# Cross attention: two output slabs issued ahead of the value slabs, two query turns inside the query product

### What is the reference?

```python
def cross_attention(h, mk, mv, wq, wo):
    n, t, _ = h.shape
    q = (h @ wq).reshape(n, t, X_HEADS, X_HEAD_DIM)                       # 4 heads of 256
    s = jnp.einsum('nqhd,nkhd->nhqk', q, mk).astype(jnp.float32) * (X_HEAD_DIM ** -0.5)
    p = jax.nn.softmax(s, axis=-1).astype(mv.dtype)
    o = jnp.einsum('nhqk,nkhd->nqhd', p, mv).reshape(n, t, X_HEADS * X_HEAD_DIM)
    return o @ wo
...
        mk, mv = memory_kv(mem_prompt, wx_k[l], wx_v[l])
        xp = xp + cross_attention(rms_norm(xp, norm_mem_g[l]), mk, mv, wx_q[l], wx_o[l])
        xs = xs + cross_attention(rms_norm(xs, norm_mem_g[l]), cache_mem_k[l].astype(xs.dtype),
                                  cache_mem_v[l].astype(xs.dtype), wx_q[l], wx_o[l])
```

### What was edited?

The two output-weight slabs with buffers of their own are issued ahead of slab v0, and ahead of v0's own wait, instead of between k4's wait and k4; their wait (the query product's last tile done) stays. Turns 0 and 1 of the prompt queries, which need only the first half of the columns, go between the two halves of the contraction of the query product's second column chunk; ScalarE copies them out before that chunk's evictions. Turns 2 and 3 wait for the second prompt tile only, the sample turns for the third; the prompt scores wait for `qTx` 3 and no longer for `qTs` 1, whose wait goes to the first sample scores. No arithmetic changes.

```diff
@@ -229,10 +229,12 @@
         product(("out", l), 2, NT, "v")
         norm(3 * l + 1, range(NT - 1))
         first_chunk(("q", l), 3 * l + 1)
+        for j in range(2):
+            wide(("qTx", l, j), "a")
         for t in range(NT):
             jobs.append((("q", l, 1, t), (3 * (big[0] % 2) + t,), "a"))
         big[0] += 1
-        for j in range(4):
+        for j in range(2, 4):
             wide(("qTx", l, j), "a")
         for j in range(2):
             wide(("qTs", l, j), "a")
@@ -1020,19 +1022,19 @@
                 if at_layer <= s < at_layer + R and s % R < len(half_ffn.slots):
 
                     half_ffn.wait_split(sp, half_ffn.n - 1, len(half_ffn.slabs) - len(half_ffn.slots) + s % R)
+                if how == "mem" and name == "cache_mem_v" and where[1] == 0:
+                    l = where[0]
+                    wait_filled(sp, "q", l, 1, NT - 1)
+                    src = a["wx_o"][l].rearrange("(k p) n -> p k n", p=P)
+                    for g in range(2):
+                        sp.dma_start(w_raw(l, 4 + g).rearrange("p (k n) -> p k n", k=4),
+                                     src[:, 4 * g:4 * g + 4, 0:512]).then_inc(s_wown[g], 16)
                 if s >= R:
                     key = SLABS[s - R][3]
                     if key[0] == "split":
                         sp.wait_ge(s_wsplit, 8 * key[1] + key[2] + 1)
                     else:
                         wait_filled(sp, *key)
-                if how == "mem" and name == "cache_mem_k" and where[1] == 4:
-                    l = where[0]
-                    wait_filled(sp, "q", l, 1, NT - 1)
-                    src = a["wx_o"][l].rearrange("(k p) n -> p k n", p=P)
-                    for g in range(2):
-                        sp.dma_start(w_raw(l, 4 + g).rearrange("p (k n) -> p k n", k=4),
-                                     src[:, 4 * g:4 * g + 4, 0:512]).then_inc(s_wown[g], 16)
                 base = ring[:, (s % R) * SLAB:(s % R + 1) * SLAB]
                 if how == "rows":
                     l, k0, nk, c0, w = where
@@ -1573,21 +1575,36 @@
                             norm(3 * l + 1, (t + 1,))
                         ins = split_tile(b, hT_parts, 4 * g, wt[g], t)
                     end(ins, "q", l, 0, t)
-                split_product(("q", l), l, 2, hT_parts, 1)
-                wait_emptied(pe, "q", l, 1, 2)
-                for j in range(4):
+
+                def turn_queries(j):
                     b = begin("qTx", l, j)
                     for k in range(2):
                         for t in range(2):
                             ins = turn(b[:, k * 256 + t * P:k * 256 + (t + 1) * P],
                                        qx[:, t, (2 * j + k) * P:(2 * j + k + 1) * P])
                     end(ins, "qTx", l, j)
+
+                for g in range(2):
+                    wt = w_parts(l, 2 + g)
+                    for t in range(NT):
+                        b = begin("q", l, 1, t) if g == 0 else bank[BANK["q", l, 1, t][0]]
+                        ins = split_tile(b, hT_parts, 4 * g, wt, t)
+                        if g:
+                            end(ins, "q", l, 1, t)
+                    if g == 0:
+                        wait_emptied(pe, "q", l, 0, 1)
+                        for j in range(2):
+                            turn_queries(j)
+                wait_emptied(pe, "q", l, 1, 1)
+                for j in range(2, 4):
+                    turn_queries(j)
+                wait_emptied(pe, "q", l, 1, 2)
                 for j in range(2):
                     b = begin("qTs", l, j)
                     for k in range(4):
                         ins = turn(b[:, k * P:(k + 1) * P], qx[:, 2, (4 * j + k) * P:(4 * j + k + 1) * P])
                     end(ins, "qTs", l, j)
-                wait_emptied(pe, "qTs", l, 1)
+                wait_emptied(pe, "qTx", l, 3)
                 for j in range(4):
                     b = begin("xs", l, j)
                     for i in range(2):
@@ -1609,6 +1626,8 @@
                             end(ins, "kTs", l, 2 * r + n2, j)
 
                 def sample_scores(r):
+                    if r == 0:
+                        wait_emptied(pe, "qTs", l, 1)
                     wait_emptied(pe, "kTs", l, 2 * r + 1, 2)
                     wait_emptied(pe, "kTs", l, 2 * r + 1, 3)
                     b = begin("xss", l, r)
@@ -1953,6 +1972,11 @@
                 squares(3 * l + 1, (2,))
                 h_high(3 * l + 1, (1,))
                 w_high(act, l, 2)
+
+                def queries_T(j):
+                    copy(qxT[:, 2 * j:2 * j + 2, :],
+                         bank[BANK[("qTx", l, j)][0]][:, :].rearrange("p (k n) -> p k n", k=2), "qTx", l, j)
+
                 for c in range(2):
                     for t in range(NT):
                         if (c, t) == (0, 0):
@@ -1961,10 +1985,11 @@
                             h_high(3 * l + 1, (2,))
                         if (c, t) == (1, 0):
                             w_high(act, l, 3)
+                            for j in range(2):
+                                queries_T(j)
                         copy(qx[:, t, c * 512:(c + 1) * 512], bank[BANK[("q", l, c, t)][0]][:, :], "q", l, c, t)
-                for j in range(4):
-                    copy(qxT[:, 2 * j:2 * j + 2, :],
-                         bank[BANK[("qTx", l, j)][0]][:, :].rearrange("p (k n) -> p k n", k=2), "qTx", l, j)
+                for j in range(2, 4):
+                    queries_T(j)
                 act.wait_ge(s_zero, l + 1)
                 for j in range(2):
                     b = bank[BANK[("qTs", l, j)][0]]
```

### What did one profiled run look like?

The page is one execution under the profiler, slowest core; times in us unless marked ns, Lnnn a source line. Parts: engine busy times, 40 slices in busy tenths (PEclk is TensorE's granted clock), DMA queues, the critical chain, the costliest instruction groups (busy, mean ns, idle before and its releaser), DMA issues.

```text
span 1636.5 us, 21412 instructions
## 1 busy us (share of the span) xinstructions
PE 1522.8 (93%) x7995; PEld 1257.5 (77%) x7995; DVE 1003.6 (61%) x1304; ACT 739.5 (45%) x897; POOL 163.5 (10%) x270
## 2 busy tenths in 40 slices
PE   5989999977999999899999998959999999999996
PEld 4875677756998899688657776748888888888885
DVE  3592654344434334339546534357999999999996
ACT  3423433433333333242253334226767676776663
POOL 2361200000000000132402000010000000000001
PEclk9999999998999999999999999959999999999998
DMA  6825454292434334252554617278999999999992
GB/s 229 250 95 188 155 170 141 80 359 90 149 124 139 117 103 141 103 159 91 176 178 147 212 62 279 101 289 283 348 342 365 341 331 347 343 367 339 332 343 93
DMA packets 176576, 347.72 MB, mean 212 GB/s; under 512 B 7114, under 2 KB 48348, under 8 KB 176240
## 3 DMA queue, kind: packets, MB, share of 16 engines
q1 hardware_dynamic: 162224, 316.17, 55.7%
q0 software_dynamic: 5936, 19.92, 3.7%
q10 hardware_dynamic: 8352, 10.75, 1.9%
HBM read 335.20 MB, written 13.48 MB: 213 GB/s over the span
## 4 chain that ended last, share of the span: by engine, by line
PE 82%; DVE 8%; DMA 5%; ACT 3%; issue 1%; POOL 1%; SPq 0%; DVEq 0%; ACTq 0%; POOLq 0%
PE bank L1162 21%; PE bank L1163 21%; PE bank L1164 21%; PE bank L1124 5%; PE bank L1088 5%; DVE arena L2343 2%; DMA ring<-in_cache_mem_k 2%; PE bank L1544 2%; DVE arena L2345 1%; DVE ring_low_parts L978 1%; DMA ring<-in_cache_mem_v 1%; DMA out_new_mem_k_prompt<-arena 1%; ACT arena L1735 1%; PE bank L1596 1%; PE bank L1665 1%; PE bank L1296 1%
## 5 line engine op out<-in xcount | busy, mean ns | idle before, releaser
L1162 PE MATMUL bank<-arena_parts,features_parts 128*128 128x512 f32 (+2 forms) x1056 | 406.6, 385 | 17.7 <-DVE ring_low_parts L978 9.7
L1164 PE MATMUL bank<-arena_parts 128*128 128x512 f32 (+1 forms) x928 | 359.6, 388 | 0.0
L808 ACT ACTIVATE arena_parts<-ring 128x2048 fp32r<-128x2048 f32 (+1 forms) x116 | 199.2, 1756 | 117.3 <-PE bank L1164 117.3
L1163 PE MATMUL bank<-ring_low_parts,features_parts 128*128 128x512 f32 (+2 forms) x664 | 250.2, 377 | 0.0
L1162 PEld LDWEIGHTS bank<-arena_parts,features_parts 128*128 128x128 f32 x1056 | 201.7, 191 | 55.6 <-issue 12.7
L1163 PE MATMUL bank<-arena_parts 128*128 128x384 f32 (+1 forms) x594 | 212.5, 358 | 0.0
L1164 PEld LDWEIGHTS bank<-arena_parts 128*128 128x128 f32 x928 | 176.9, 191 | 35.7
L1735 ACT ACTIVATE arena<-bank 128x512 f32<-128x512 f32 (+3 forms) x160 | 85.2, 568 | 229.1 <-PE bank L1164 138.2
L1164 PE MATMUL bank<-arena_parts,features_parts 128*128 128x512 f32 (+1 forms) x480 | 179.3, 374 | 0.0
L813 DVE TENSOR_TENSOR ring_low_parts<-ring,arena_parts 128x2048 fp32r<-128x2048 f32 (+1 forms) x80 | 164.3, 2085 | 9.1 <-ACT arena_parts L808 9.1
L813 DVE TENSOR_TENSOR arena_parts<-ring,arena_parts 128x2048 fp32r<-128x2048 f32 (+1 forms) x36 | 75.7, 2113 | 130.0 <-ACT arena_parts L808 130.0
(11 more groups left out here) (298 smaller groups left out, 2215.0 us busy)
## 6 DMA issues: line engine op xcount, KB each, us to landing
ring<-in_w_in SPq DMA_DIRECT2D x20, 1024.0 KB, 7.5
ring<-in_moe_w_gate SPq DMA_DIRECT2D x20, 1024.0 KB, 7.1
ring<-in_moe_w_up SPq DMA_DIRECT2D x20, 1024.0 KB, 9.0
mem_kv<-in_moe_w_gate SPq DMA_DIRECT2D x20, 1024.0 KB, 8.3
arena<-in_moe_w_up SPq DMA_DIRECT2D x20, 1024.0 KB, 8.2
arena<-in_moe_w_down SPq DMA_DIRECT2D x20, 1024.0 KB, 5.1
ring<-in_cache_mem_k SPq DMA_DIRECT2D x16, 1024.0 KB, 7.1
ring<-in_cache_mem_v SPq DMA_DIRECT2D x16, 1024.0 KB, 8.3
```

The costliest lines, as they stand in the source:

```text
L808: nc.scalar.activation(self.part(s, 0), self.raw(s), ACT.Copy).then_inc(self.high, 1)
L1162: nc.tensor.matmul(out, left[0], right[0], start=start, stop=False)
L1163: nc.tensor.matmul(out, left[0], right[1], start=False, stop=False)
L1164: return nc.tensor.matmul(out, left[1], right[0], start=False, stop=stop)
```

### How fast was the old version?

| what | before |
|---|---|
| time, median of 3 | 1637.05 us (1637.03 to 1643.08) |
| the profiled execution | 1638.39 us, span 1636.5 us |
| PE busy | 1522.8 us, 93% |
| VectorE, ScalarE busy | 1003.6 us (61%), 739.5 us (45%) |
| HBM read | 335.20 MB, 213 GB/s over the span |
| chain that ended last | PE 82%, DVE 8%, DMA 5%, ACT 3% |
| of that chain, cached keys and values landing | 2% and 1% |

### Did it help?

Run time went down by 0.7%.

The changed kernel took 1628.67 us (median of 6 runs, 1624.89 to 1632.13) beside 1638.03 us for the kernel before in the same comparison (median of 6, 1637.01 to 1643.08). The ratio is 0.993, with a 95% interval of 0.9915 to 0.9945: 11.5 us less, between 9 and 14. The two medians by themselves differ by 9.4 us, which lies inside that interval. The profiled execution's span fell from 1636.5 to 1626.2 us.

What follows compares the result with a forecast made beforehand. It took PE to wait twice in each layer, at the prompt scores and k4, with the rest bound by PE. 2 x (5.9 + 1.9) = 15.6 us, less some 2.6 us, gave 1624 us, between 1618 and 1631.

Steps and rivals of the forecast that it cites:

- the 2.6 us taken off: In each layer, splits of the two output slabs on ScalarE and VectorE may delay copies of turned keys: some 2.6 us deducted.
- The main cause: Cross attention, each layer: output slabs moved from in front of k4 to an idle transfer stretch; k4 lands 5.9 us earlier.
- the prediction's second estimate: The same slab move sized by bandwidth: 2 MB at 400 GB/s, 5.2 us a layer.
- the step: The slab move's term at PE's wait for k4: landing near 331.2 instead of 337.1 us, 5.9 us a layer.
- The query turns: End of query product: two turns inside cost 0.9 us, gap before prompt scores 2.3 against 5.1 us; net 1.9 a layer.

### Why was the prediction right, and what it mis-sized?

The prediction was 1624 us (1618 to 1631) with 0.84 for faster; the kernel took 1628.67 us. The saving was forecast as 13 us from 1637 us, and measured as 11.5 us, with an interval of 9 to 14. The mechanism was right; that the total came so near is in part luck. The terms summed to 15.6 us, the stages of the trace gained 14, and the 2.6 us taken off were for a delay that did not come, while some 4 us of the gain were lost elsewhere in the profiled execution, which nothing in the prediction foresaw (see below).

**The main cause: 2 MB taken out of a stretch in which PE waits for transfers.** Said: the two output slabs stand in front of k4 in a stretch at 400 GB/s, and moved to where nothing is transferred they give 5.9 us a layer. Right in kind. With this move alone the kernel took 0.9942 of the time before, 9.5 us less, and the stretch from the prompt scores to pair 2's values fell from 56.1 to 50.8 us in layer 0 and from 56.2 to 50.9 us in layer 1. The term was 5.3 us and not 5.9. The 5.9 came from k4's landing time alone (10.78 less 5.8 us, and an issue 0.9 us sooner), the prediction's second estimate, 2 MB at 400 GB/s or 5.2 us, from the rate. The bytes at the stretch's rate fit better: with the slabs issued behind k5, k4 was early and its wait gone, but PE waited 4.5 us (layer 0) and 6.2 us (layer 1) for the value slab v2, and the stretch took 57.9 and 56.2 us, no less than with the slabs in front of k4. With the slabs issued behind v1, where the transfers still had room, the whole gain was there (ratio 0.9925, stretch 51.0 and 51.6 us).

That transfers issued behind others on one queue begin in their order is what the Trainium skill says as well (DMA: Bandwidth & Descriptors, section "Two DMAs through the same engine are not ordered": on one queue of an engine descriptors start in order, though they may end otherwise). The trace agrees with it: k4, issued right behind two slabs of 1 MB, needed 10.78 us, and 5.2 us for 2 MB at 400 GB/s with the ring's median landing of 5.8 us make 11.0 (an estimate).

**What the step left out: the clock.** The prediction counted the wait as transfer time alone. Of the 5.0 us gained in layer 0 between the prompt scores and pair 2's values, 3.3 us are waiting: PE's idle stretches at slabs and copies between scores and pair 2's values from k4 on were 5.59 + 0.57 + 0.61 + 0.61 = 7.4 us before and 2.21 + 0.49 + 0.55 + 0.53 + 0.33 = 4.1 us after. The other 1.7 us is that k4 and k5 are turned in 3.9 us instead of 5.6, since the granted clock, at 0.66 in these turns before, stays at 1.00. In layer 1 it is 3.1 us of waiting and 2.1 us of turns (6.08 against 3.94 us). This says where PE's time went, and not that the clock is a second gain on top of the 2 MB: work that is faster may only wait longer for the next slab, and no run changed the clock alone. With the slabs issued behind v1, layer 1 had 16 value matmuls at the low clock (3.39 instead of 1.92 us), and its stretch was only 0.6 us longer than layer 0's, so part of such a loss is taken up by the waits. In the cross attention of all these profiles the clock fell at each wait of PE of 4.5 us or more: at k4 in both layers of the kernel before and of the one with the query turns alone, and at v2 with the slabs behind k5. Of the waits of 2.2 to 2.9 us some had a fall behind them and some had none. The Trainium skill describes this switching between 1.2 and 2.4 GHz by how busy TensorE has been (TensorE: Matmul & The Clock Gate, Part 1), and the falls at the long waits agree.

**The query turns.** Said: two of the four turns of prompt queries, moved inside the query product, cost the product 0.9 us, and the gap between it and the prompt scores shrinks from 5.1 to 2.3 us, 1.9 us net a layer. Right. In stretches at the full clock the product took 34.75 us before (928.44 to 963.19 us, layer 1) and 35.62 after (259.16 to 294.78 us, layer 0), 0.87 more; the gap went from 4.8 us to 1.84 and 2.21 us. With the query turns moved and the slabs left in front of k4 the kernel took 0.998 of the time, 3.3 us less (0.8 to 5.7), where the prediction had 3.8 us.

**The 2.6 us taken off** for the splits of the output slabs, which might hold up the copies of turned keys: not seen, in either layer. After the change every idle time of PE over 0.2 us from k4 to pair 2's values ends with a slab's landing, none with a copy.

**Where the rest went.** Between the starts of the prompt scores and of pair 2's values the stages gain 5.0 to 5.2 us a layer, and around the query turns 1.8 to 2.1, some 14 us in all, but the profiled span fell by 10.3 us. PE was 8.5 us ahead at pair 2's values in layer 0 (356.03 against 347.56 us) and only 4.6 us ahead when layer 1's query product began (928.44 against 923.86 us), with no changed code between. The lead was still 8.5 us at 409.80 against 401.34 us and had become 5.2 us at 692.76 against 687.60 us. Between these the clock was granted at half in one place more; by stretch, before and then after, in the feed-forward part of layer 0:

```profile
541.00:548.00 7.00, 6.86 (x31) 5.35 (x29) 1.48 (x3) 2.02 (x2) 0.00 (x0) 1.00 0.01 2
550.30:558.00 7.70, 7.08 (x41) 7.08 (x42) 4.89 (x3) 0.00 (x0) 0.00 (x0) 1.00 0.80 280
```

```profile
541.00:549.00 8.00, 5.93 (x19) 5.94 (x20) 6.34 (x3) 0.95 (x1) 0.00 (x0) 0.57 0.61 207
549.00:555.00 6.00, 6.00 (x36) 6.00 (x35) 0.00 (x0) 0.60 (x1) 0.00 (x0) 1.00 0.67 248
```

Falls at the start of the query product cancel out in the comparison: the kernel before had one in layer 0, where that product took 36.32 instead of 34.75 us, and the changed one in layer 1, 37.25 instead of 35.62 us. The mean granted clock varies between executions of one and the same kernel. The 11 of the 21 runs of the kernel before with a mean clock of 0.968 or less had a median of 1642.0 us, the 10 with 0.969 or more 1638.2 us. The Trainium skill says likewise (TensorE: Matmul & The Clock Gate, Part 1), for the start of a kernel, that how many matmuls run at the low rate varies from run to run. The earlier start of that part does not decide whether the clock falls near 545 us. With the slab move alone, which starts it early too, the clock fell (0.79 in 541 to 549 us), but with the slabs behind v1, as early, it stayed at 1.00 from 541 to 560 us; with the query turns alone and with the slabs behind k5, where the part starts as late as before, it fell (0.84 and 0.69 in 549 to 560 us), and in the kernel before, as profiled, it did not. What does decide it stays open. Over all runs the saving is a little under the stages' sum of 14 us: 11.5 us, with an interval of 9 to 14.

### What carries over to other kernels?

When several transfers feed a stretch in which the engine waits for them, bytes that aren't needed there cost about their time at the stretch's rate; here taking out 2 MB gave 5.3 us a layer, with them in either of the two places tried the stretch took 55 to 58 us, and with them where the transfers had room 51 us. Look in the DMA strip for slices with room ahead of the stretch and issue them there. Size such a move by bytes over rate (5.2 us here), not by the landing time of the one slab that stands behind (5.9 us). And look at the granted clock behind each long wait of TensorE: the work behind a wait that goes may run faster as well, though part of that can turn into waiting for the next transfer.

### What did the runs show of the hardware?

Behind a wait of about 5.5 us at k4 the 32 transposes took 5.0 to 6.1 us, at a mean granted clock of 0.58 to 0.72 (four such waits, in two kernels), against 3.7 us in one piece where there was no wait. Single runs of one kernel on one chip lay between 1636.51 and 1644.31 us, 0.5% apart, with the longer ones at a lower mean clock; for a change of half a per cent one pair of profiles is too little.
